# Loading the first two heads' weights as pairs in casting DMAs, in a decoder block on eight cores; and a wait of the gate stage moved to one PSUM bank

## The chip, the cores and the metric

The kernel runs as one program on all 8 cores of one Trainium2 chip (two dies of four cores). Each core works on half of one batch element's query blocks and does not exchange data with the others. The metric is the device time in microseconds of the slowest core. The result is the median of several runs.

## The reference, cut to what matters

Per batch element of 4096 positions by 1024 channels:

```
h = RMSNorm(x)
q, k, v, z_a, u, v_b, z_b, g_a, g_b = split(h @ W_in)       # 9 sections of 1024 columns
A = per-head RMSNorm(differential causal attention with ALiBi(q, k, v)) * 0.8 * SiLU(z_a)   # 8 heads of 128
B = GELU(u) * (W_s LN(GELU(v_b)) + b) * SiLU(z_b)
y = RMSNorm(x + (sigmoid(g_a) * (A @ W_a) + sigmoid(g_b) * (B @ W_b)) @ W_out)
```

The change touches how the columns of k, q and v for the first two heads reach the core, the order in which their projections are computed, and the point at which the first products of the v_b section may start.

## The kernel before, in words

**The first stage.** SyncE's queue (SP) loads x in 32 tiles of 128 rows (512 KB, rows of 4 KB) into ten buffers (`NX`, L582); from the eleventh on, tile t waits until tile t - 10 has been normalised (L581). ScalarE (ACT) squares and takes the root (L919, L927), VectorE (DVE) normalises into bf16 (L1067), TensorE (PE) transposes (L693), and DVE or ACT copies the transposed tile to `hT` (L1073, L933). Between the transposes PE computes the projections of the first two heads. A unit is one PSUM bank of 512 columns, made of eight quanta: K (units 0 to 7) and Q (8 to 11) at L737, V (12 to 19) at L743, so 20 units for a head and 40 in all. Units are computed in the order of `first_units` (L242), and `first_schedule` (L260) gives how many quanta follow the transposes of each tile: none up to tile 3, then up to 11, never past the units whose tiles have been transposed. PE issues all of that in one fixed order, so a unit that waits holds every transpose behind it. The banks 4 to 7 take the units in turn; ACT evicts the even ones (L942, L945), DVE the odd ones (L1084, L1087), also in a fixed order with the copies of the tiles.

In the kernel before, `first_units` lets the second head (p = 1) trail the first one by a group of four tiles: the three units of head 0 on the first group, then head 0 on group i and head 1 on group i - 1. This goes with the loads: the K, Q and V columns of head 0 come as three float32 loads of 512 B rows on SP's queue, between the x tiles (L587), and GpSimd (POOL) casts each (L640). After each cast POOL issues a casting load of the second head's 128 columns, also rows of 512 B in memory and 256 B in SBUF (L642). Later head pairs are loaded by `pair_weights` (L623): 256 columns, 1024 rows of 1 KB in memory and 512 B in SBUF for each of K, Q and V.
**Attention** (L748 to L825) goes over 8 heads in steps. PE mixes scores, products with V, and the units of later heads; at the end of the last head these units are 15 tiles of z_a, in bank 7, which DVE copies to `zraw` (L1080).

**The gate stage** (from L843) begins on PE once the last exponential is done and, in the kernel before, once DVE has made the last of the 15 z_a copies (L844). Then two small products ("rw", L849), then 32 units of the v_b section (L856), and so on. `psum_uses` (L275) deals out the banks in the order

```
    order, filled = [0, 1, 2, 3, 7, 4, 5, 6], [0] * 8
    units = [("rw", hf) for hf in range(2)]
    units += [("vb", hf, s) for hf in range(2) for s in range(NOWN)]
```

so that the rw products take banks 0 and 1, the first two v_b units banks 2 and 3, the third bank 7, and the seventh bank 0 again. A bank is used again only when its reader has emptied it (`ready`, L828). The reader of the rw banks is DVE at L1217, which stands in DVE's program behind the last out copies, the last pieces of the attention's output and 14 small operations of a reciprocal root (L1203 to L1206).

Of the kernel before, what the change touches and what calls it, by code (L numbers as in the profile page):

```python
# [14 lines left out]
D = 1024  # L15
# [3 lines left out]
NH = 8  # L19
# [222 lines left out]
def first_units():  # L242

    def of(p, i):
        kinds = (i, 8 + i, 12 + i) if i < 4 else (i, 12 + i)
        return [(p, u) for u in kinds]

    out = of(0, 0)  # L250
    for i in range(1, 8):
        out += of(0, i) + of(1, i - 1)
    return out + of(1, 7)

def group_of_unit(u):
# [42 lines left out]
def build_nc():  # L299
# [32 lines left out]
    def semaphore(name):  # L332
        return es.enter_context(nc.semaphore(name))

    with es:
# [27 lines left out]
        with es1:  # L363
            hT_oth = sbuf(es1, "hT_oth", [128, 8, NOWN * 128], BF16)
            tri01 = sbuf(es1, "tri01", [128, 128], F32)
            trim = sbuf(es1, "trim", [128, 256], BF16)
            bias = sbuf(es1, "bias", [128, NBIAS], F32)
            lamv = sbuf(es1, "lamv", [128, 4 * 64], F32)
            junkp = sbuf(es1, "junkp", [128, 64], F32)
            st0 = sbuf(es1, "st0", [128, 4 * NB], F32)  # L370
            V, KT, QT, wqkv, wQ, wK, wV = [], [], [], [], [], [], []

            def head_set(i):
                V.append(sbuf(es1, "V%d" % i, [128, NB, VW + 1], BF16))
                KT.append(sbuf(es1, "KT%d" % i, [128, SEQ], BF16))
                QT.append(sbuf(es1, "QT%d" % i, [128, NOWN * 128], BF16))

            head_set(0)
            P = [sbuf(es1, "P%d" % i, [128, 2, 512], BF16) for i in range(NP)]
            head_set(1)  # L380
            fo = [sbuf(es1, "fo%d" % i, [128, 8, VW], F32) for i in range(2)]
            fin = [sbuf(es1, "fin%d" % i, [128, 4, 128], F32) for i in range(2)]
            head_set(2)
            for b_ in range(2):
                wqkv.append(sbuf(es1, "wqkv%d" % b_, [128, 3, 8, 256], BF16))
                for i, w_ in enumerate((wQ, wK, wV)):
                    w_.append(wqkv[b_][:, i])
            rl = sbuf(es1, "rl", [128, 12], F32)

            xt = [o_n[:].rearrange("p s d -> p (s d)").bitcast(F32)[:, i * D:(i + 1) * D] for i in range(8)]
            xt += [fo[i][:].rearrange("p r e -> p (r e)")[:, 0:D] for i in range(2)]
            xs = [P[i][:].rearrange("p m n -> p (m n)") for i in range(NXS)]
            third = [KT[2][:].bitcast(F32)[:, 0:D], KT[2][:].bitcast(F32)[:, D:2 * D],
                     V[2][:].rearrange("p b e -> p (b e)").bitcast(F32)[:, 0:D]]
            wf = [x.rearrange("p (k c) -> p k c", k=8) for x in third]
            gbc = V[2][:].rearrange("p b e -> p (b e)").bitcast(F32)[:, D:2 * D]
            wst = fo[1][:].rearrange("p r e -> p (r e)")[:, 0:1024].rearrange("p (g t) -> p g t", g=8)
        with es2:  # L400
# [28 lines left out]
        s_x = [semaphore("s_x%d" % i) for i in range(NX)]  # L429
        s_wqkv = [[semaphore("s_w%s%d" % (c, i)) for c in "kqv"] for i in range(2)]  # L430
        s_wz = semaphore("s_wz")
        s_wf = [semaphore("s_wf%s" % c) for c in "kqv"]
        s_wc = semaphore("s_wc")
        s_second = [semaphore("s_second%s" % c) for c in "kqv"]
        s_wh = [semaphore("s_wh%d" % i) for i in range(NWB)]
        s_c2 = semaphore("s_c2")
        s_fg = semaphore("s_fg")
# [131 lines left out]
        def sp_program():  # L569
            e = nc.sync  # L570
            for t in range(NB):
                if t == 1:
                    e.dma_start(out=gbc, in_=ng_d[:].partition_broadcast(128)).then_inc(s_gbc, 16)
                    e.dma_start(out=ident[:], in_=ident_d[:, :]).then_inc(s_const, 16)
                if t == NX:
                    e.dma_start(out=sgc[:], in_=sgc_d[:, :]).then_inc(s_sgc, 16)
                    e.dma_start(out=lamv[:], in_=lam_d[:].partition_broadcast(128)).then_inc(s_lamv, 16)
                    e.dma_start(out=trim[:], in_=tri_d[:, :]).then_inc(s_mask_c, 16)
                    e.dma_start(out=bias[:], in_=bias_d[:, :]).then_inc(s_bias, 16)
                if t >= NX:  # L580
                    e.wait_ge(s_xs, t - NX + 1)  # L581
                e.dma_start(out=xt[t % NX], in_=x_d[t * 128:(t + 1) * 128, :]).then_inc(s_x[t % NX], 16)  # L582

                if t in (2, 4, 6):
                    i = t // 2 - 1
                    c0 = (C_K, C_Q, C_V)[i] + HEADS[0] * 128
                    e.dma_start(out=wf[i], in_=w_in_d[:, c0:c0 + 128].rearrange("(dc p) c -> p dc c", p=128)  # L587
                                ).then_inc(s_wf[i], 16)

            e.wait_ge(s_xs, NB - 2)
            e.dma_start(out=wst, in_=wst_d.rearrange("g s t -> s g t")).then_inc(s_c2, 16)
            e.dma_start(out=tri01[:], in_=tri01_d[:, :]).then_inc(s_c2, 16)
            e.dma_start(out=c3[:].rearrange("p g t -> p (g t)"), in_=bs_d[:].partition_broadcast(128)).then_inc(s_c2, 16)
            e.dma_start(out=lng[:], in_=lng_d[:, :]).then_inc(s_c2, 16)
            e.dma_start(out=lnb[:], in_=lnb_d[:, :]).then_inc(s_c2, 16)

            full(e, ("ya", NOWN - 1))
            for s in range(8):  # L600
                e.dma_start(out=xr[s], in_=x_d[s * 128:(s + 1) * 128, :]).then_inc(s_xr[s], 16)

            e.wait_ge(s_unit, 32)
            e.dma_start(out=fgb, in_=fg_d[:].partition_broadcast(128)).then_inc(s_fg, 16)

            full(e, ("y", 0, 1, 3, 3))
            for s in range(8, NOWN):
                e.dma_start(out=xr[s], in_=x_d[s * 128:(s + 1) * 128, :]).then_inc(s_xr[s], 16)
            for s in range(NOWN):
                for hf in range(2):  # L610
                    e.wait_ge(s_fo2, 2 * s + hf + 1)
                    e.dma_start(out=out_d[s * 128:(s + 1) * 128, hf * 512:(hf + 1) * 512],
                                in_=xr[s][:, hf * 512:(hf + 1) * 512]).then_inc(s_out, 16)
            e.wait_ge(s_out, 16 * 2 * NOWN)

        def pool_program():
            e = nc.gpsimd

            def v_ones(b_):  # L620
                e.memset(V[b_][:, :, 128:129], 1.0).then_inc(s_vones, 1)

            def pair_weights(pp):  # L623
                hp = HEADS[2 * pp] // 2
                for wt, c0, s_w in ((wK, C_K, 0), (wQ, C_Q, 1), (wV, C_V, 2)):
                    e.dma_start(out=wt[pp % 2][:], in_=w_in_d[:, c0 + hp * 256:c0 + (hp + 1) * 256].rearrange(
                        "(dc p) c -> p dc c", p=128)).then_inc(s_wqkv[pp % 2][s_w], 16)

            def gate_weights(n, ch):
                src, c0 = WSRC[n]  # L630
# [1 line left out]
                            in_=src[:, c0 + ch * 256:c0 + (ch + 1) * 256].rearrange(  # L632
                                "(dc p) c -> p dc c", p=128)).then_inc(s_wh[n % NWB], 16)

            v_ones(0)
            v_ones(1)
            for i, (wt, c0) in enumerate(((wK, C_K), (wQ, C_Q), (wV, C_V))):
                w0 = HEADS[0] % 2 * 128
                e.wait_ge(s_wf[i], 16)
                e.tensor_copy(out=wt[0][:, :, w0:w0 + 128], in_=wf[i]).then_inc(s_wc, 1)  # L640
                w0 = HEADS[1] % 2 * 128
                e.dma_start(out=wt[0][:, :, w0:w0 + 128],  # L642
                            in_=w_in_d[:, c0 + HEADS[1] * 128:c0 + HEADS[1] * 128 + 128].rearrange(
                                "(dc p) c -> p dc c", p=128)).then_inc(s_second[i], 16)

            e.wait_ge(s_x[(NB - 1) % NX], 16 * ((NB - 1) // NX + 1))
            pair_weights(1)
            e.wait_ge(s_xs, NB)
            e.wait_ge(s_wc, 3)
            v_ones(2)  # L650
            e.wait_ge(s_proj, 2 * NPROJ)
            pair_weights(2)
# [32 lines left out]
        def pe_program():  # L685
# [10 lines left out]
            def quantum(k, first=None):  # L696
# [26 lines left out]
                if q == 0 and u in (0, 8, 12):  # L723

                    i = {0: 0, 8: 1, 12: 2}[u]
                    if p == 0:
                        e.wait_ge(s_wc, i + 1)
                    elif p == 1:
                        e.wait_ge(s_second[i], 16)
                    elif p % 2 == 0:  # L730
                        e.wait_ge(s_wqkv[wi][i], 16 * (p // 4 + wi))
                if u < 12:
                    wt = wK[wi] if u < 8 else wQ[wi]
                    tg = u if u < 8 else u - 8
# [93 lines left out]
            def ready(key):  # L828
                b, used = USE[key]
                if used:  # L830
                    e.wait_ge(s_empty[b], used)
                elif 4 <= b < 7:
                    e.wait_ge(s_oc[b - 4], 4 * NH)
                return b

            def channel_major(key, wt, srcT, c4, tg):
# [4 lines left out]
                mm.then_inc(s_full[b], 1)  # L841

            e.wait_ge(s_exp, NSTEPS)  # L843
            e.wait_ge(s_pev, evicted(NH, NZ - 1))  # L844

            e.wait_ge(s_wsb, 1)
            for hf in range(2):
                b = ready(("rw", hf))
# [543 lines left out]
```

## Time and profile before

| | |
|---|---|
| median of 3 runs | 1219.56 us (1218.49 to 1220.71) |
| profiled execution | 1216.44 us, span of its slowest core 1215.3 us |
| spans of the 8 cores | 1206.4 to 1215.3 us |
| busy share of the span, core 0 | PE 95%, ACT 53%, DVE 47%, POOL 16% |
| DMA share in the first four slices of the span (30.4 us each) | 0.9, 0.9, 0.5, 0.4 |
| PE busy in the first three slices | 0.2, 0.6, 0.9 |

The profiled execution is one run of the program; the span of its slowest core is 1.1 us less than its time, which also holds what lies around the instructions. A busy share near 1 says that PE sets the time except where its slices are thin: the first two. Those are where the DMA engines are full.

### The profile page before, as it was taken

To read this page: it belongs to the slowest core of one execution; us is meant where nothing else is said; L and a number is where in the kernel's file an instruction comes from. 1 tells how busy PE (TensorE), PEld (TensorE's weight loads), DVE (VectorE), ACT (ScalarE), POOL (GpSimd) and SP (SyncE) were. 2 spreads that over 40 slices of the span, in tenths; PEclk is the share of its full clock that TensorE was granted. 3 is DMA by queue.
4 is the path that set the end of the run, shared out by engine and by line. 5 is a ranking of instruction groups with operands and counts; after the bars stand their busy time and mean duration, and the time that the engine had idled before them with its cause. 6 is when DMAs were issued, how large, how long until landed. Compare 5 with 4: busy or idle time off the path is not lost.

```text
span 1215.3 us, 27259 instructions; the slowest of 8 cores (1206.4 to 1215.3 us)
## 1 busy us (share of the span) xinstructions
PE 1150.9 (95%) x10098; PEld 679.2 (56%) x10098; DVE 570.2 (47%) x1022; ACT 646.3 (53%) x917; POOL 188.7 (16%) x268
## 2 busy tenths in 40 slices
PE   2699999999999999999999879999999999999997
PEld 1477567657567667658677434445554444444443
DVE  3586332532633533433556679723476222233377
ACT  3563688788688788787665523633323111111153
POOL 2000320420421321323213400100000010101000
PEclk9799999999999999999999999999999999999999
DMA  9954400000400000000200742432353050715024
GB/s 245 263 168 79 53 2 2 2 2 2 54 2 2 2 2 2 1 2 4 35 2 3 84 56 36 61 44 36 101 108 53 1 70 1 185 24 70 1 104 173
DMA packets 69390, 64.90 MB, mean 53 GB/s; under 512 B 5904, under 2 KB 58640, under 8 KB 69264
## 3 DMA queue, kind: packets, MB, share of 16 engines
q0 software_dynamic: 52000, 25.43, 16.4%
q1 hardware_dynamic: 17264, 37.73, 9.6%
q8 instruction: 86, 1.41, 0.5%
q14 instruction: 40, 0.33, 0.1%
HBM read 80.19 MB, written 8.39 MB: 73 GB/s over the span
## 4 chain that ended last, share of the span: by engine, by line
PE 87%; DVE 5%; DMA 4%; issue 2%; SPq 1%; ACT 0%; POOL 0%; DVEq 0%; ACTq 0%; POOLq 0%
PE psall L839 30%; PE psall L780 14%; PE psall L737 13%; PE psall L743 9%; PE psall L761 9%; PE psall L856 5%; PE psall L907 5%; DMA sb_wqkv<-w_in 3%; PE psall L716 1%; DMA sb_V<-w_in 1%; SPq L582 1%; DVE sb_o_n L1127 1%; DVE sb_fo L1102 1%; DVE sb_fin L1129 1%; PE psall L693 1%
## 5 line engine op out<-in xcount | busy, mean ns | idle before, releaser
L980 ACT ACTIVATE sb_P<-psall,sb_bias 128x1024 bf16<-128x1024 f32 (+2 forms) x480 | 434.7, 967 | 145.5 <-PE psall L761 145.4
L839 PE MATMUL psall<-sb_hT_own,sb_wh 128*128 128x512 bf16 x1160 | 268.6, 379 | 0.0
L780 PE MATMUL psall<-sb_V,sb_P 128*128 128x129 bf16 x3192 | 221.8, 220 | 11.3 <-DVE sb_fo L1102 8.2
L780 PEld LDWEIGHTS psall<-sb_V,sb_P 128*128 128x128 bf16 x3192 | 195.0, 98 | 52.0 <-issue 22.8
L671 POOL TENSOR_TENSOR sb_P<-sb_P,sb_trim 128x256 bf16<-128x256 bf16 x208 | 140.6, 701 | 417.6 <-ACT sb_P L980 417.2
L839 PEld LDWEIGHTS psall<-sb_hT_own,sb_wh 128*128 128x128 bf16 x1160 | 111.5, 98 | 125.8
L1012 ACT ACTIVATE sb_tA<-psall 128x512 bf16<-128x512 f32 x96 | 57.3, 597 | 219.4 <-PE psall L839 219.3
L761 PE MATMUL psall<-sb_QT,sb_KT 64*128 64x512 bf16 (+3 forms) x1272 | 135.4, 301 | 4.8 <-ACT sb_P L980 2.7
L737 PE MATMUL psall<-sb_hT_own,sb_wqkv 128*128 128x512 bf16 x512 | 129.7, 391 | 1.3 <-DVE sb_KT L1084 1.3
L1087 DVE CAST sb_V<-psall 128x512 bf16<-128x512 f32 x59 | 40.7, 690 | 141.9 <-PE psall L743 141.6
L761 PEld LDWEIGHTS psall<-sb_QT,sb_KT 64*128 64x128 bf16 x1272 | 49.7, 94 | 51.9 <-issue 24.8
L737 PEld LDWEIGHTS psall<-sb_hT_own,sb_wqkv 128*128 128x128 bf16 x512 | 45.4, 100 | 58.4 <-issue 20.2
L1084 DVE CAST sb_KT<-psall 128x512 bf16<-128x512 f32 x53 | 36.6, 690 | 80.4 <-PE psall L737 79.9
L743 PE MATMUL psall<-sb_wqkv,sb_hT_own 128*128 128x128 bf16 x1024 | 66.7, 219 | 0.6 <-DMA sb_wqkv<-w_in 0.4
L743 PE MATMUL psall<-sb_wqkv,sb_hT_oth 128*128 128x128 bf16 x1024 | 65.0, 219 | 0.5 <-DVE sb_V L1087 0.5
L743 PEld LDWEIGHTS psall<-sb_wqkv,sb_hT_own 128*128 128x128 bf16 x1024 | 58.1, 98 | 12.5 <-issue 11.1
L737 PE MATMUL psall<-sb_hT_oth,sb_wqkv 128*128 128x512 bf16 x256 | 64.5, 381 | 0.3 <-DVE sb_KT L1084 0.3
L743 PEld LDWEIGHTS psall<-sb_wqkv,sb_hT_oth 128*128 128x128 bf16 x1024 | 58.2, 98 | 10.1 <-issue 7.9
L1279 DVE TENSOR_TENSOR sb_Z<-sb_tA,psall 128x512 bf16<-128x512 bf16 x32 | 22.0, 688 | 87.9 <-ACT sb_tA L1012 87.9
L839 PE MATMUL psall<-sb_YB,sb_wh 128*128 128x512 bf16 x256 | 60.5, 379 | 0.0
L839 PE MATMUL psall<-sb_YA,sb_wh 128*128 128x512 bf16 x256 | 60.5, 379 | 0.0
L856 PE MATMUL psall<-sb_wh,sb_hT_own 128*128 128x512 bf16 x256 | 57.1, 387 | 0.0
(131 smaller groups left out, 1014.6 us busy)
## 6 DMA issues: line engine op xcount, KB each, us to landing
sb_o_n<-x SPq DMA_DIRECT2D x34, 512.0 KB, 10.6
sb_wh<-w_in POOLq DMA_DIRECT2D x24, 512.0 KB, 11.8
sb_wqkv<-w_in POOLq DMA_DIRECT2D x11, 512.0 KB, 7.7
sb_YA<-x SPq DMA_DIRECT2D x8, 512.0 KB, 9.3
out<-sb_o_n SPq DMA_DIRECT2D x16, 256.0 KB, 2.1
out<-sb_YA SPq DMA_DIRECT2D x16, 256.0 KB, 2.1
sb_fo<-x SPq DMA_DIRECT2D x6, 512.0 KB, 12.8
sb_wh<-w_a POOLq DMA_DIRECT2D x4, 512.0 KB, 6.7
```

Of the source, the lines that this page charges most:

```text
L671: e.tensor_tensor(out=blk, in0=blk, in1=msk.unsqueeze(1).to_broadcast([128, 2, 128]), op=ALU.mult).then_inc(s_mask, 1)
L737: mm = e.matmul(bank(b), lhsT=wt[:, q, w0:w0 + 128], rhs=ht[:, q, lo:lo + 512], start=(q == 0), stop=(q == 7))
L743: mm = e.matmul(bank(b)[:, b4 * 128:(b4 + 1) * 128], lhsT=ht[:, dc, lb * 128:(lb + 1) * 128], rhs=wV[wi][:, dc, w0:w0 + 128], start=(dc == ...
L761: mm = e.matmul(S[:, off:off + c1 - c0], lhsT=KT[p % 3][64 * m:64 * m + 64, bi * 128:(bi + 1) * 128], rhs=QT[p % 3][64 * m:64 * m + 64, G ...
L780: mm = e.matmul(reg, lhsT=P[n % NP][:, m, a:a + 128], rhs=V[p % 3][:, NOWN * which + j, 0:VW], start=first, stop=False, skip_group_check=True)
L839: mm = e.matmul(bank(b), lhsT=wt[:, dc, c4 * 128:(c4 + 1) * 128], rhs=srcT[:, dc, tg * 512:(tg + 1) * 512], start=(dc == 0), stop=(dc == 7))
L856: mm = e.matmul(bank(b), lhsT=hT_own[:, dc, s * 128:(s + 1) * 128], rhs=WB[hf][:, dc, :], start=(dc == 0), stop=(dc == 7))
L907: mm = e.matmul(bank(b), lhsT=MT[:, ec, s * 128:(s + 1) * 128], rhs=WB[hf][:, ec, :], start=(ec == 0), stop=(ec == 7))
L980: ex = e.activation(out=P[n % NP][:, :, a:b], in_=S[:, :, a:b], func=AF.Exp, scale=0.125, bias=bias[:, col:col + 1])
L1012: e.activation(out=tA[a % 2][:], in_=bank(b), func=func).then_inc(s_empty[b], 1)
L1084: e.tensor_copy(out=dst[p % 3][:, lo:lo + 512], in_=bank(b)).then_inc(s_pev, 1)
L1087: e.tensor_copy(out=V[p % 3][:, vg * 4:(vg + 1) * 4, 0:128], in_=bank(b).rearrange("p (b e) -> p b e", b=4)).then_inc(s_pev, 1)
```

## The change

It has two parts. First, `pair_weights` is cut into `head_weights`, one load of 256 columns for one of K, Q and V, and the first pair is loaded by it as well: K at once, Q when x tile 1 has landed, V when x tile 3 has landed, all casting on POOL's queue. The three float32 loads on SP, the three casts and the three loads of the second head go, with their semaphores. `first_units` now lists, for each group of tiles, head 0's units and then head 1's. Second, PE no longer waits for DVE's last z_a copy ahead of the gate stage, but at the first use of bank 7.

```
 def first_units():
-    out = of(0, 0)
-    for i in range(1, 8):
-        out += of(0, i) + of(1, i - 1)
-    return out + of(1, 7)
+    out = []
+    for i in range(8):
+        for p in range(2):
+            out += [(p, u) for u in ((i, 8 + i, 12 + i) if i < 4 else (i, 12 + i))]
+    return out
...
-                if t in (2, 4, 6):
-                    i = t // 2 - 1
-                    c0 = (C_K, C_Q, C_V)[i] + HEADS[0] * 128
-                    e.dma_start(out=wf[i], in_=w_in_d[:, c0:c0 + 128].rearrange("(dc p) c -> p dc c", p=128)
-                                ).then_inc(s_wf[i], 16)
...
+            def head_weights(pp, i):
+                hp = HEADS[2 * pp] // 2
+                wt, c0 = ((wK, C_K), (wQ, C_Q), (wV, C_V))[i]
+                e.dma_start(out=wt[pp % 2][:], in_=w_in_d[:, c0 + hp * 256:c0 + (hp + 1) * 256].rearrange(
+                    "(dc p) c -> p dc c", p=128)).then_inc(s_wqkv[pp % 2][i], 16)
...
+            head_weights(0, 0)
             v_ones(0)
             v_ones(1)
-            for i, (wt, c0) in enumerate(((wK, C_K), (wQ, C_Q), (wV, C_V))):
-                w0 = HEADS[0] % 2 * 128
-                e.wait_ge(s_wf[i], 16)
-                e.tensor_copy(out=wt[0][:, :, w0:w0 + 128], in_=wf[i]).then_inc(s_wc, 1)
-                w0 = HEADS[1] % 2 * 128
-                e.dma_start(out=wt[0][:, :, w0:w0 + 128],
-                            in_=w_in_d[:, c0 + HEADS[1] * 128:c0 + HEADS[1] * 128 + 128].rearrange(
-                                "(dc p) c -> p dc c", p=128)).then_inc(s_second[i], 16)
+            e.wait_ge(s_x[1], 16)
+            head_weights(0, 1)
+            e.wait_ge(s_x[3], 16)
+            head_weights(0, 2)
...
-                    if p == 0:
-                        e.wait_ge(s_wc, i + 1)
-                    elif p == 1:
-                        e.wait_ge(s_second[i], 16)
-                    elif p % 2 == 0:
-                        e.wait_ge(s_wqkv[wi][i], 16 * (p // 4 + wi))
+                    if p % 2 == 0:
+                        e.wait_ge(s_wqkv[wi][i], 16 * (p // 4 + 1))
...
                 elif 4 <= b < 7:
                     e.wait_ge(s_oc[b - 4], 4 * NH)
+                elif b == 7:
+                    e.wait_ge(s_pev, evicted(NH, NZ - 1))
                 return b
...
             e.wait_ge(s_exp, NSTEPS)
-            e.wait_ge(s_pev, evicted(NH, NZ - 1))
-
             e.wait_ge(s_wsb, 1)
```

The quanta done by the end of each tile's turn follow from `first_schedule`: before, 11, 22, 24, 24, 24, 35 for tiles 4 to 9; after, 11, 22, 33, 44, 48, 59.

## Rows read from the trace of the kernel before

**Rows 1.** The page's part 4, the chain that ended last, by engine

```profile
PE 87%; DVE 5%; DMA 4%; issue 2%; SPq 1%; ACT 0%; POOL 0%; DVEq 0%; ACTq 0%; POOLq 0%
```

**Rows 2.** Spans of two cores, then the first score products of cores 0 and 1

```profile
core 0: 1215.3 us, clock 0.989
core 1: 1206.4 us, clock 0.992
...
125.78 0.61 PE L761 MATMUL psall<-sb_QT,sb_KT 64*128 64x512 bf16 x4 [0.94 <-DVE sb_V L1087]
...
118.76 0.61 PE L761 MATMUL psall<-sb_QT,sb_KT 64*128 64x512 bf16 x4 [0.94 <-DVE sb_V L1087]
```

**Rows 3.** PE's timeline, core 0, first stage: start us, us, what, idle before

```profile
26.64 4.49 PE L737 MATMUL psall<-sb_hT_own,sb_wqkv 128*128 128x512 bf16 x11
...
35.72 0.61 PE L693 MATMUL psall<-sb_ident,sb_P 128*128 128x128 bf16 x8 [0.83 <-DVE sb_P L1067]
38.45 1.01 PE L693 MATMUL psall<-sb_ident,sb_P 128*128 128x128 bf16 x8 [2.12 <-DVE sb_P L1067]
47.10 1.01 PE L693 MATMUL psall<-sb_ident,sb_P 128*128 128x128 bf16 x8 [7.64 <-DVE sb_P L1067]
47.91 4.10 PE L737 MATMUL psall<-sb_hT_own,sb_wqkv 128*128 128x512 bf16 x11
```

**Rows 4.** ACT's timeline: the square of x tile 10

```profile
43.79 1.06 ACT L919 ACTIVATE sb_junk<-sb_o_n 128x1024 bf16<-128x1024 f32 x1 [8.75 <-DMA sb_o_n<-x]
```

**Rows 5.** The chain over the first stage: a transposition, a K unit, a V unit

```profile
111.63 0.45 PE psall L693 x8
...
114.30 1.73 PE psall L737 x8
116.03 1.79 PE psall L743 x32
```

**Rows 6.** DMA by queue from 38 to 49 us: packets, MB, share of 16 engines

```profile
q1 hardware_dynamic: 809, 2.90, 82.7%
q0 software_dynamic: 809, 0.20, 22.7%
```

**Rows 7.** The same from 882 to 884, then from 1052 to 1054 us

```profile
q1 hardware_dynamic: 167, 0.60, 80.4%
q0 software_dynamic: 167, 0.09, 30.8%
...
q1 hardware_dynamic: 109, 0.40, 61.4%
q0 software_dynamic: 112, 0.06, 27.0%
```

**Rows 8.** Second head's Q (POOL's timeline; us to landing), its V (chain)

```profile
21.29 0.88 POOL L642 DMA_DIRECT2D sb_wqkv<-w_in  x1
...
sb_wqkv<-w_in POOLq DMA_DIRECT2D x1, 256.0 KB, 25.1
...
28.94 31.02 DMA sb_wqkv<-w_in
```

**Rows 9.** POOL issues beside a busy q1; DMA by queue from 1046 to 1048 us

```profile
1042.34 1.76 POOL L631 DMA_DIRECT2D sb_wh<-w_b  x2 [51.75 <-PE psall L839]
...
q0 software_dynamic: 33, 0.02, 6.2%
```

**Rows 10.** PE's and DVE's timeline, core 0, where the gate stage begins

```profile
714.60 1.89 PE L716 MATMUL psall<-sb_hT_own,sb_wqkv 128*128 128x512 bf16 x8
719.59 0.59 PE L849 MATMUL psall<-sb_wsb,sb_ones 128*128 128x512 bf16 x2 [3.11 <-DVE sb_wqkv L1080]
...
718.65 0.69 DVE L1080 COPY sb_wqkv<-psall 128x512 f32<-128x512 f32 x1 [0.17 <-DVE sb_rl L1114]
...
729.47 2.04 DVE L1217 SCALAR_TENSOR_TENSOR sb_c<-psall,sb_lnb,sb_c 128x128 f32<-128x128 f32 x8
```

**Rows 11.** Windows, the same place: busy of PE, PEld, DVE, ACT, POOL; PEclk

```profile
720.00:722.00 2.00, 2.00 (x6) 0.70 (x5) 1.79 (x4) 0.00 (x0) 0.00 (x0) 0.52 0.00 0
```

More of the change, by code:

```diff
@@ L242, in first_units @@
 def first_units():
-    def of(p, i):
-        kinds = (i, 8 + i, 12 + i) if i < 4 else (i, 12 + i)
-        return [(p, u) for u in kinds]
-    out = of(0, 0)
-    for i in range(1, 8):
-        out += of(0, i) + of(1, i - 1)
-    return out + of(1, 7)
+    out = []
[3 more added lines that the diff above has]
+    return out
 def group_of_unit(u):
@@ L394, in build_nc @@
             xs = [P[i][:].rearrange("p m n -> p (m n)") for i in range(NXS)]
-            third = [KT[2][:].bitcast(F32)[:, 0:D], KT[2][:].bitcast(F32)[:, D:2 * D],
-                     V[2][:].rearrange("p b e -> p (b e)").bitcast(F32)[:, 0:D]]
-            wf = [x.rearrange("p (k c) -> p k c", k=8) for x in third]
             gbc = V[2][:].rearrange("p b e -> p (b e)").bitcast(F32)[:, D:2 * D]
@@ L431, in build_nc @@
         s_wz = semaphore("s_wz")
-        s_wf = [semaphore("s_wf%s" % c) for c in "kqv"]
-        s_wc = semaphore("s_wc")
-        s_second = [semaphore("s_second%s" % c) for c in "kqv"]
         s_wh = [semaphore("s_wh%d" % i) for i in range(NWB)]
@@ L621, in v_ones @@
                 e.memset(V[b_][:, :, 128:129], 1.0).then_inc(s_vones, 1)
+            def head_weights(pp, i):
[3 more added lines that the diff above has]
+                    "(dc p) c -> p dc c", p=128)).then_inc(s_wqkv[pp % 2][i], 16)
             def pair_weights(pp):
[L624 to L627, printed above, removed]
+                for i in range(3):
+                    head_weights(pp, i)
             def gate_weights(n, ch):
@@ L648, in pool_program @@
             e.wait_ge(s_xs, NB)
-            e.wait_ge(s_wc, 3)
             v_ones(2)
```

## The prediction

> **What bounds the kernel now.** I read the chain that ended last first: 87% of it is PE, 4% DMA [rows 1]. So a change pays only where PE stands idle. Next the cores: core 0 ends 8.9 us behind core 1, and its first score products start 7.0 us later [rows 2]. Most of the difference between cores is thus made in the first stage, and an end of that stage that moves by 1 us moves the span by about 1 us. Within the stage, PE's timeline shows the reason. PE has scattered work up to 39 us, idles 7.64 us ahead of the transposes of x tile 9 at 47.10, and then never stops until 124.84, 0.94 us ahead of the first scores [rows 2, 3]. The idle time ends when x tile 10 lands: ACT waits 8.75 us for it [rows 4], and the root of tile 9 stands behind that square in ACT's program. So the stage's end is the moment at which the loads let PE go for good, plus the work that PE then still has. In the gate stage the view to read is the two timelines side by side: PE idles 3.11 us for DVE's last z_a copy [rows 10].
>
> **Part one, the work on PE.** Nothing is removed from it: 40 units and 32 transposes stay. A K or Q unit takes 1.73 us, a V unit 1.79, a transposition 0.45 [rows 5]. At 47.10 PE has done 3 units and 9 transposes. Left are 22 x 1.73 + 15 x 1.79 + 23 x 0.45 = 75.3 us. The clock is at its lower level there (11 products take 4.10 us where 11 / 8 of a unit is 2.38, and the transposes 0.4 more), which costs 2.1. With a wait of 0.4 for the second head's V, which lands at 59.96 [rows 8], the sum is 47.1 + 77.8 = 124.9: the 124.84 of the trace.
>
> After the change the third unit in PE's order is head 0's V, at quantum 16, in the turn of tile 5. Its weights are now the last 64 of 192 packets on each engine's q0. Until they land PE can do two units and 6 transposes, however early they are done. From that moment T, PE has 22 x 1.73 + 16 x 1.79 + 26 x 0.45 = 78.4 us and again 2.1 for the clock, since it will have idled. The stage ends at T + 80.5, so **the change breaks even at T = 44.3 us**. Before, the first V was not at the back of a queue: it came on SP's queue among the x tiles.
>
> **When does V land?** The x tiles and the weights share the DMA engines. From 38 to 49 us both queues moved 809 packets: one each in turn, 4 KB of x against 512 B of weights [rows 6]. With 1 KB rows, as the change has them, the counts are again alike, 167 and 167, then 109 and 112 [rows 7]. So weights come at the pace of x packets, as long as q1 has any. The 64 packets per engine of the second head's V came between 21.29 + 25.1 = 46.39 (Q's landing) and 59.96: 13.57 us, 212 ns a pair on the engine that ends last [rows 8]. A 1 KB packet takes 30.8% x 32 us / 167 = 59 ns, a 512 B one 22.7% x 176 us / 809 = 49 ns [rows 6, 7], so I take 222 ns. K's load is the first thing that POOL issues, at about 1 us. Beside a busy q1 the packets of a casting load start late: issued at 1042.34, only 33 had moved by 1048 [rows 9]. I take 4.6 us, so q0 starts at 5.6. Then 192 pairs x 222 ns = 42.6 us, **T = 48.2**. q1 will have had a start of a dozen packets by then (an estimate, at the 180 ns that a 4 KB packet takes in [rows 6]). It is also held: while PE stands at the V unit, DVE stands at the copy of tile 6, no more than 8 tiles are normalised, and SP may issue x tiles 0 to 17 only. These are 144 packets per engine, with norm_g, the identity and four small constants 192. So the last dozen weight packets have no partner and take some 60 ns, 2 us less: 46.2. I take 47.5, between the two and nearer to the row with both queues, as the constants' small packets gain nothing that I can see. The bounds: 192 ns a pair (167 pairs in 2 us) gives 42.5, 294 ns (109 pairs in 2 us) gives 62 if it lasted, which it can't for long [rows 7]; 240 ns gives 51.7. The stage ends at 47.5 + 80.5 = 128.0, **3.2 us later**, with ends of -1.8 and +7.4, and further ones thinly held.
>
> The rest of part one. The three casts on POOL and SP's three issues go; both stood beside waits for data, so nothing. POOL is never late: Q and V are issued when tiles 1 and 3 land, long before q0 gets to them. The DMA engines lose packets: 6144 of 512 B become 3072 of 1 KB, and at 49 and 59 ns on 16 engines that is 18.8 us against 11.3. This gain of 7.5 us is real; it is spent on having the V of both heads, and 8 x tiles more than before, in front of PE's third unit. The second head trails no more, so at the stage's end 4 units are left after tile 31 where there were 6; PE has the same work in both. In the turn of tile 28 there are 0 quanta where there were 7, and tile 29 may come 0 to 0.6 us late: 0. The weights of the second pair shift with the x tiles and aren't used before attention.
>
> **A rule against the trace.** The trace has one row of weights per packet of x [rows 6, 7]. The Trainium skill (DMA: Bandwidth & Descriptors, Queues, rings and completion order) says that an engine changes between queues at packets which hold several descriptors, typically 9 to 17. By that rule the weights would get as many bytes as x or more, and V would come soon; what that would be worth is the first rival.
>
> **Part two, the gate stage.** The wait goes to bank 7, the fifth in order. PE's z_a unit ends at 716.3, so the two rw products (0.43 us) and the first v_b units can start there instead of at 719.59, and by the third unit the copy of 718.65 is done: 3.2 us gained on PE [rows 10]. But the seventh v_b unit takes bank 0, which DVE empties at L1217. That row starts at 729.47 and its first four operations end at 730.5. DVE is busy with its own work until then, and nothing that PE does earlier brings it forward. PE reaches this point at 716.4 + 0.43 + 6 x 1.73 = 727.2 and idles 3.4 us. Before, it got there at 719.59 + 0.43 + 10.38 + 1.7 = 732.1, where 1.7 is what the lower clock cost after the idle 3.11 us (0.52 granted [rows 11]). So 1.5 us would be left. Does the clock fall in the new gap? After 0.83 us of idle time 8 transposes took 0.61 us, after 2.12 us 1.01 [rows 3], and after 3.11 us the clock fell. I expect it to fall after 3.4 as well and to cost 1.7 again: net **+0.2 us**. If it stays up, -1.5; if bank 0 didn't bind, -4.9.
>
> **Sum**: +3.2 + 0.2 = +3.4 us. Against the profiled execution that is 1216.44 + 3.4 = 1219.8. The median of the runs lies 3.1 above it, so I forecast a median of 1223.0. A measurement of this kernel can tell about 0.2%, 2.4 us, from no change.
>
> **Rivals.**
> 1. *The weights come first (faster).* If q0 gets more than one row per x packet, say four, the 192 rows need 48 turns of 180 + 4 x 59 ns, 20 us, and V lands at 26. PE then waits for x tile 4 (about 30 us), has 40 units and 28 transposes, 70.1 + 12.6 + 2.1 us, and ends at 115: -10 us, 1210. It decides from T below 41. For it: such turns are what a queue of small rows would want, and T falls too if x is held earlier. Against: three stretches with equal counts [rows 6, 7]. Chance 0.12.
> 2. *The two effects meet (no change).* V lands between 42 and 46, because the saved packet time is had in full, or the clock holds in the gate stage and pays 1.5 us. Then -2.4 to +2.4, 1219.5. For it: the 192 ns stretch, and other cores than core 0, which are faster. Against: in the first stage both cores of each pair stream, and 212 ns is the measured pace there. Chance 0.27.
> 3. *V lands far later (over 52).* The engine that ends last lags by more once the constants come between: +8 us or more, 1228 to 1232. Chance 0.08.
> 4. My forecast, T from 46 to 52, +2.4 to +8: chance 0.53.
>
> Faster 0.12, within 0.2% 0.27, slower 0.61. The range 1216.5 to 1230.0 leaves out the first rival and the far end of the third.
>
> **What would show it.** In the changed kernel's trace: q0 and q1 with equal packet counts from about 6 us on; an idle of PE for Q's weights near 25 to 34 us and one for V's that ends at 47.5 (L743 released by the weights' DMA); PE solid from there, with first scores at 129; every later landmark shifted by that. At the gate stage: no idle before L849, one of about 3.4 us before the seventh v_b unit released by DVE L1217, and a granted clock below 1 right after. The prediction is wrong if V lands before 44, if PE waits for nothing there, or if the shift of the first scores isn't found in the spans.

## The result, and the profile after

The changed kernel takes 1226.56 us (median of 4 runs) against 1219.49 us before, and the ratio is 1.0048, with a 95% interval of 1.0029 to 1.0066: 5.9 us slower, between 3.5 and 8.0. One of the four runs was disturbed (1277.45 us); here and below the medians keep such runs and the ratios leave them out, so that the two can disagree by 1 to 2 us. The other three are 1223.96, 1225.57 and 1227.55, and a fifth on record is 1224.45. The forecast was 1223.0, or +3.4 us.

The profiled execution took 1223.96 us with a span of 1222.8, on core 2. Core 0 has the same span, so its rows can be set beside those of before. The chain by engine, where before was [rows 1]:

```profile
PE 86%; DVE 6%; DMA 4%; issue 3%; ACT 0%; DVEq 0%; SPq 0%; POOL 0%; ACTq 0%; POOLq 0%
```

It looks the same, since a stage that ends 7 us later is half a percent of a chain. PE's timeline shows where the 7 us went. Core 2, first stage (start us, us, what, idle before and its releaser), where core 0 before was [rows 3]:

```profile
25.60 3.29 PE L718 MATMUL psall<-sb_hT_own,sb_wqkv 128*128 128x512 bf16 x8
35.78 0.58 PE L718 MATMUL psall<-sb_hT_own,sb_wqkv 128*128 128x512 bf16 x1 [6.89 <-DMA sb_wqkv<-w_in]
...
50.19 2.72 PE L724 MATMUL psall<-sb_wqkv,sb_hT_own 128*128 128x128 bf16 x24 [10.69 <-DMA sb_wqkv<-w_in]
52.70 1.06 PE L678 MATMUL psall<-sb_ident,sb_P 128*128 128x128 bf16 x8
...
116.30 0.61 PE L678 MATMUL psall<-sb_ident,sb_P 128*128 128x128 bf16 x8 [0.51 <-DVE sb_P L1048]
117.06 1.67 PE L718 MATMUL psall<-sb_hT_oth,sb_wqkv 128*128 128x512 bf16 x7 [0.16 <-ACT sb_hT_oth L914]
...
132.90 0.61 PE L742 MATMUL psall<-sb_QT,sb_KT 64*128 64x512 bf16 x4 [0.94 <-DVE sb_V L1068]
```

K's unit runs at 25.6, then PE idles 6.9 us for Q's weights and 10.7 us for V's, its third unit. Before, its longest idle time was 7.64 us, for an x tile. First scores on core 2 come at 132.90 where they came at 126.31, on core 0 at 133.07 where they came at 125.78 [rows 2]: 6.6 and 7.3 us of the spans' 7.6 and 7.5. The three rows that follow are POOL's issues of Q and V, and V's weights in the chain:

```profile
13.14 0.88 POOL L611 DMA_DIRECT2D sb_wqkv<-w_in  x1 [10.17 <-DMA sb_o_n<-x]
17.20 0.87 POOL L611 DMA_DIRECT2D sb_wqkv<-w_in  x1 [3.18 <-DMA sb_o_n<-x]
```

```profile
17.20 32.86 DMA sb_wqkv<-w_in
```

V's load is in flight for 32.86 us; no x tile holds PE up any more. The DMA queues of core 2 (packets, MB, share of 16 engines), from 15 to 19 us and from 22 to 25 us, where before was [rows 6]:

```profile
q1 hardware_dynamic: 291, 1.07, 79.2%
q0 software_dynamic: 231, 0.12, 24.8%
...
q1 hardware_dynamic: 229, 0.84, 77.7%
q0 software_dynamic: 230, 0.12, 32.3%
```

One weight row for one x packet, as the trace of before had it. From 15 to 19 us q0 gets less on this core and others, but not on core 0 (289 rows for 288 packets); the likely reason is that on some engines K's rows were through and Q's had not begun, which no row here shows. Equal counts alone would also fit turns of many rows on both queues. Short stretches tell the two apart. From 22.2 to 22.4 us on core 2:

```profile
q1 hardware_dynamic: 15, 0.06, 86.1%
q0 software_dynamic: 15, 0.01, 45.6%
```

At the 180 ns of an x packet, 0.2 us is about one pair on each of the 16 engines. In the fifteen stretches of 0.2 us from 22 to 25 us the two counts lie between 13 and 18 and are never more than 3 apart. With turns of nine rows on each side an engine would be at one queue or the other in so short a time, and the counts would differ by some 7 (an estimate, from 180 and 59 ns a packet and engines out of step). So the turns are of one row, or nearly.

The start of the gate stage on core 0, where before was [rows 10]: PE, then DVE.

```profile
721.82 1.89 PE L701 MATMUL psall<-sb_hT_own,sb_wqkv 128*128 128x512 bf16 x8
723.55 0.59 PE L830 MATMUL psall<-sb_wsb,sb_ones 128*128 128x512 bf16 x2
723.98 10.52 PE L837 MATMUL psall<-sb_wh,sb_hT_own 128*128 128x512 bf16 x48
737.84 2.55 PE L837 MATMUL psall<-sb_wh,sb_hT_own 128*128 128x512 bf16 x7 [3.34 <-DVE sb_c L1198]
...
725.87 0.69 DVE L1061 COPY sb_wqkv<-psall 128x512 f32<-128x512 f32 x1 [0.17 <-DVE sb_rl L1095]
736.70 2.03 DVE L1198 SCALAR_TENSOR_TENSOR sb_c<-psall,sb_lnb,sb_c 128x128 f32<-128x128 f32 x8
```

The 3.11 us of idle time ahead of the rw products are gone. In their place stand 3.34 us ahead of the seventh v_b unit, released by DVE's read of the rw bank, 48 products later; all eight cores show 3.34 there. On core 2 the gap ends at 737.85, and the window behind it has a granted clock of 0.60 (the last three numbers are clock, DMA share and GB/s), as the one of before had 0.52 [rows 11]:

```profile
738.00:740.00 2.00, 2.00 (x7) 0.78 (x6) 1.90 (x6) 0.00 (x0) 0.00 (x0) 0.60 0.00 0
```

### The profile page after: what moved, and what is told of

Its sections match the earlier page's. It is cut to its first block, busy times and chain, and to the rows that moved or that the text cites. A ratio compares the mean times of both kernels' runs of the same rounds, so it can differ in the third digit from the quotient of the medians.

```text
span 1222.8 us, 27125 instructions; the slowest of 8 cores (1217.4 to 1222.8 us)
## 1 busy us (share of the span) xinstructions
PE 1140.7 (93%) x9975; PEld 680.4 (56%) x10098; DVE 569.7 (47%) x1022; ACT 646.1 (53%) x917; POOL 185.0 (15%) x265
## 4 chain that ended last, share of the span: by engine, by line
PE 86%; DVE 6%; DMA 4%; issue 3%; ACT 0%; DVEq 0%; SPq 0%; POOL 0%; ACTq 0%; POOLq 0%
PE psall L822 29%; PE psall L761 13%; PE psall L718 13%; PE psall L724 10%; PE psall L742 9%; PE psall L888 4%; PE psall L837 4%; DMA sb_wqkv<-w_in 3%; PE psall L701 2%; DMA sb_o_n<-x 1%; PE psall L678 1%; DVE sb_fo L1083 1%; DVE sb_o_n L1108 1%; DVE sb_fin L1110 1%; DVE sb_ss_all L1113 1%
## 5 line engine op out<-in xcount | busy, mean ns | idle before, releaser
L761 PE MATMUL psall<-sb_V,sb_P 128*128 128x129 bf16 x3192 | 221.4, 220 | 11.6 <-DVE sb_fo L1083 8.5
L761 PEld LDWEIGHTS psall<-sb_V,sb_P 128*128 128x128 bf16 x3192 | 194.7, 98 | 51.7 <-issue 22.5
L718 PE MATMUL psall<-sb_hT_own,sb_wqkv 128*128 128x512 bf16 x474 | 120.3, 386 | 12.1 <-DMA sb_wqkv<-w_in 6.9
L724 PE MATMUL psall<-sb_wqkv,sb_hT_own 128*128 128x128 bf16 x1024 | 68.5, 222 | 10.8 <-DMA sb_wqkv<-w_in 10.7
L742 PEld LDWEIGHTS psall<-sb_QT,sb_KT 64*128 64x128 bf16 x1272 | 49.7, 94 | 51.9 <-issue 25.1
L718 PE MATMUL psall<-sb_hT_oth,sb_wqkv 128*128 128x512 bf16 x227 | 59.9, 380 | 3.6 <-issue 2.5
```

What stands on the lines that cost most here:

```text
L718: mm = e.matmul(bank(b), lhsT=wt[:, q, w0:w0 + 128], rhs=ht[:, q, lo:lo + 512], start=(q == 0), stop=(q == 7))
L724: mm = e.matmul(bank(b)[:, b4 * 128:(b4 + 1) * 128], lhsT=ht[:, dc, lb * 128:(lb + 1) * 128], rhs=wV[wi][:, dc, w0:w0 + 128], start=(dc == ...
L742: mm = e.matmul(S[:, off:off + c1 - c0], lhsT=KT[p % 3][64 * m:64 * m + 64, bi * 128:(bi + 1) * 128], rhs=QT[p % 3][64 * m:64 * m + 64, G ...
L761: mm = e.matmul(reg, lhsT=P[n % NP][:, m, a:a + 128], rhs=V[p % 3][:, NOWN * which + j, 0:VW], start=first, stop=False, skip_group_check=True)
```

## The experiments

Twelve kernels ran. Ratios are against the kernel before, with their 95% intervals.

| kernel | median, us | ratio | interval |
|---|---|---|---|
| gate part only | 1218.54 | 1.0000 | 0.9983 to 1.0016 |
| loads and order only | 1223.72 | 1.0042 | 1.0026 to 1.0059 |
| order by kind | 1221.27 | 1.0016 | 1.0001 to 1.0030 |
| new loads, old order | 1230.55 | 1.0086 | 1.0060 to 1.0113 |
| x in 2 KB rows | 1218.95 | 0.9992 | 0.9972 to 1.0013 |
| x in 2 KB rows, weights at once | 1212.31 | 0.9931 | 0.9905 to 0.9957 |
| x held from tile 6 | 1214.32 | 0.9966 | 0.9950 to 0.9982 |
| rw products late (on the kernel before) | 1214.47 | 0.9968 | 0.9950 to 0.9986 |
| x held from tile 8, rw late | 1205.97 | 0.9886 | 0.9863 to 0.9909 |
| the same, weights at once | 1208.40 | 0.9902 | 0.9880 to 0.9924 |
| from tile 7, weights at once, rw late | 1208.29 | 0.9902 | 0.9881 to 0.9923 |

The twelfth kernel, x held from tile 8 with the gate stage as in the changed kernel, has no ratio: only two of its four runs can be compared, 1210.65 and 1213.11 us, with a median of 1219.22 before.

### The two parts alone

The kernel before with the gate's edit:

```
-            e.wait_ge(s_pev, evicted(NH, NZ - 1))
...
+                elif b == 7:
+                    e.wait_ge(s_pev, evicted(NH, NZ - 1))
```

> The kernel before with only the second part: PE no longer waits for the last z_a copy ahead of the gate stage. My theory: PE starts the gate stage 3.1 us earlier and then waits 3.3 us for DVE's L1217-like operation (the first reader of the rw banks) before its seventh v_b unit, the clock falls there instead, and the time is the same as before, 1219.5 us +- 1 (+0.2 forecast). Rival, the clock's price falls away: -1.5 us. Rival, the wait was the cost: -3 to -5 us.

Measured: 1.0000. On core 4, PE's gate stage:

```profile
714.76 0.59 PE L849 MATMUL psall<-sb_wsb,sb_ones 128*128 128x512 bf16 x2
715.19 10.52 PE L856 MATMUL psall<-sb_wh,sb_hT_own 128*128 128x512 bf16 x47
729.05 16.31 PE L856 MATMUL psall<-sb_wh,sb_hT_own 128*128 128x512 bf16 x66 [3.34 <-DVE sb_c L1217]
```

The window from 730 to 732 us has the lower clock, exactly 0.50:

```profile
730.00:732.00 2.00, 2.00 (x6) 0.76 (x5) 1.90 (x4) 0.00 (x0) 0.00 (x0) 0.50 0.00 0
```

So the wait was moved and not removed, on all eight cores (3.33 or 3.34 us), and the lower clock moved with it. It is the trace that shows this: the time's interval is 2 us to each side and could not tell +0.2 from the rival's -1.5. The changed kernel without the gate's edit:

> The changed kernel with the gate stage's wait back in its old place, so the first part alone. My theory: it carries the whole loss, +5 to +7 us against before; first scores on the slowest core near 133 us as in the changed kernel. Rival, the gate part shares in the loss: 1 to 3 us less than the changed kernel.

Measured: 1.0042, inside the interval of the whole change. First scores came at 127.2 to 131.4 us, on no core at the 133 that I had written; V landed at 45.4 to 49.7 in this execution. The loss is the first part's, within the 2 us or so that these intervals leave.

### How the end of the stage hangs on V's landing

The changed kernel with its units ordered by kind within a group:

```
-    for i in range(8):
-        for p in range(2):
-            out += [(p, u) for u in ((i, 8 + i, 12 + i) if i < 4 else (i, 12 + i))]
+    for i in range(8):
+        for u in ((i, 8 + i, 12 + i) if i < 4 else (i, 12 + i)):
+            out += [(p, u) for p in range(2)]
```

> The changed kernel with its units in the order K of both heads, Q of both, V of both within a group, so that V's weights are needed at the fifth unit and not at the third. My theory: V still lands near 50 us, PE has two more units (2 x 1.73 us) behind it by then, and the first scores come 3.5 us earlier than in the changed kernel, the time likewise: about +2 to +3 us against before. Rival, the stage is bound by the arrival of the x tiles and not by V: no difference to the changed kernel.

And the old order of units with the new loads:

> The changed kernel with the old order of units (the second head one group behind), the new loads kept. My theory: the loads and not the order make the loss, V is the third unit in both orders; the first scores come within 1 us of the changed kernel's, time +5 to +7 us against before. Rival, the group-by-group order costs (its tail without products after tile 28): 1 to 3 us less than the changed kernel.

Every kernel has eight cores, and V lands at another time on each. That gives a test of the sum "T + a constant". From PE's timeline of every core, the start of the first V product (T) and of the first scores:

| kernel | T on the 8 cores | scores minus T |
|---|---|---|
| changed kernel | 46.4 to 50.4 | 81.6 to 82.9 |
| loads and order only | 45.4 to 49.7 | 81.4 to 82.7 |
| order by kind | 46.2 to 51.5 | 77.6 to 79.0 |
| new loads, old order | 47.2 to 49.1 | 86.7 to 89.4 |
| x in 2 KB rows | 37.1 to 44.7 | 81.7 to 82.9 |

In the changed kernel the work left behind V is the same on all cores within 1.3 us, though V's landing differs by 4. Two more units done ahead of it (order by kind) take 4 us off, where 3.5 were expected, and the kernel is 3 to 4 us faster than with the changed order, and 2 us slower than before, just clear of its interval. The x tiles bind nothing here: V lands as late as ever and the stage ends sooner.

The old order missed what I expected: I had written "within 1 us of the changed kernel's" scores, and they are 5 us later; the time is 10.5 us above before by the ratio, not 5 to 7. Core 0 of that kernel, PE around V's landing:

```profile
48.49 2.72 PE L727 MATMUL psall<-sb_wqkv,sb_hT_own 128*128 128x128 bf16 x24 [12.23 <-DMA sb_wqkv<-w_in]
51.01 1.06 PE L681 MATMUL psall<-sb_ident,sb_P 128*128 128x128 bf16 x8
51.86 1.03 PE L727 MATMUL psall<-sb_wqkv,sb_hT_own 128*128 128x128 bf16 x8
52.71 0.62 PE L681 MATMUL psall<-sb_ident,sb_P 128*128 128x128 bf16 x8
55.24 0.61 PE L681 MATMUL psall<-sb_ident,sb_P 128*128 128x128 bf16 x8 [1.91 <-DVE sb_P L1051]
57.37 1.01 PE L681 MATMUL psall<-sb_ident,sb_P 128*128 128x128 bf16 x8 [1.52 <-DVE sb_P L1051]
58.18 4.90 PE L721 MATMUL psall<-sb_hT_own,sb_wqkv 128*128 128x512 bf16 x11
```

The old schedule allows 24 quanta up to tile 8. Once V is there, PE has nothing between the transposes of tiles 7, 8 and 9 and waits for DVE's normalisation twice; then the clock is down again (11 products in 4.90 us). The new order has 48 quanta by tile 8 and fills this place. So the two halves of the first part pull apart: the loads lose more than the change does, and the order gives some 5 us of it back. That DVE's waits and the clock make up the 5 us is read from this timeline; no run takes them apart.

### The turns of the two queues

Each x tile in two loads of 512 columns, so that a packet of x is 2 KB (the waits for x tiles on POOL and ACT then count to 32 where they counted to 16):

```
-                e.dma_start(out=xt[t % NX], in_=x_d[t * 128:(t + 1) * 128, :]).then_inc(s_x[t % NX], 16)
+                for hf in range(2):
+                    e.dma_start(out=xt[t % NX][:, hf * 512:(hf + 1) * 512],
+                                in_=x_d[t * 128:(t + 1) * 128, hf * 512:(hf + 1) * 512]).then_inc(s_x[t % NX], 16)
```

> The changed kernel with each x tile loaded in two DMAs of 2 KB rows on SP's queue. My theory (one weight row per x packet): each turn moves half as much x, a pair takes about 150 ns, V's 192 packets are through at about 35 us instead of 50, PE starts for good then, and the first scores come some 12 us earlier than in the changed kernel; the time is 4 to 8 us below before. Rival (what counts is the bytes that lie ahead, not the turns): V lands near 50 us as before and the time stays at +5 us.

V landed at 37 to 45 us: earlier than 50, but not at 35, and the time is that of the kernel before and not below it. The packet counts of core 4 say why. From 16 to 20 us, and from 25 to 30 us:

```profile
q1 hardware_dynamic: 679, 1.23, 100.9%
q0 software_dynamic: 4, 0.00, 0.4%
...
q1 hardware_dynamic: 558, 0.91, 57.8%
q0 software_dynamic: 560, 0.29, 45.0%
```

The turns are one for one again. But POOL issues Q only when x tile 1 is in, at 15.32 us on this core, when K's rows are nearly through (52 packets from 14 to 16 us), and q0 stands all but empty for 4 us while x fills the engines. The hole is in five cores: they moved 0 to 49 rows in these 4 us and had V at 42.9 to 44.7 us, the other three moved 193 to 261 and had it at 37.1 to 41.9. Without that hole:

```
             head_weights(0, 0)
+            head_weights(0, 1)
+            head_weights(0, 2)
             v_ones(0)
             v_ones(1)
-            e.wait_ge(s_x[1], 32)
-            head_weights(0, 1)
-            e.wait_ge(s_x[3], 32)
-            head_weights(0, 2)
```

> The changed kernel with x in 2 KB rows, and K, Q and V issued one behind the other at the start, not at x tiles 1 and 3. With 2 KB rows alone V came at 38 to 45 us, not at 35: Q was issued at 15.3 us, when K's rows were through, and q0 moved 4 packets from 16 to 20 us. My theory: with that hole gone the 192 turns of about 150 ns end at 34 to 37 us on all cores, PE's V unit starts there, first scores near 118 to 120 us, time 3 to 6 us below before. Rival (turns are not the price, V comes when the bytes ahead are through): V no earlier than 42 us, time as with 2 KB rows alone.

Measured: 6.7 us below before by the medians, 8.4 by the ratio (5.2 to 11.6), where 3 to 6 were expected. On the five cores where PE still waits for V, it starts at 35.2 to 38.3 us (core 7 first, core 6 last), and first scores come at 114.1 to 121.8. From 16 to 20 us q0 moved 441 rows beside 443 x packets, on the slowest core of this kernel:

```profile
q1 hardware_dynamic: 443, 0.81, 67.2%
q0 software_dynamic: 441, 0.23, 42.2%
```

That is 145 ns a pair, for the 150 of the theory and the 222 of 4 KB packets. The same weights, between smaller turns of x, come some 12 us sooner. Two edits are in this, since the weights are also issued at once, and no run has that with 4 KB rows. In the changed kernel it could have given little: from 15 to 19 us q0 moved at most 120 rows less than q1 did packets (core 5), which is some seven turns or 1.7 us (an estimate). With 2 KB rows alone V already came 6 to 9 us sooner, so the rival that counts the bytes ahead of V fails.

### Giving the weights the engines

SP's loads of x wait for head 0's V weights, from tile 8 (as here) or from tile 6:

```
                 if t >= NX:
                     e.wait_ge(s_xs, t - NX + 1)
+                if t == 8:
+                    e.wait_ge(s_wqkv[0][2], 16)
```

> The changed kernel, but SP issues x tile 6 and the later ones only when V's weights have landed. My theory: with q1 empty the weights come at full pace, V lands near 25 us; tiles 6 and 7 come a few us late, then PE runs through, first scores near 112 to 116 us, the time 10 to 14 us below before. Rival (the DMA engines' total load is what binds the first stage, in whatever order): first scores stay at 125 us or later, time at or above before.

> As the kernel that holds x from tile 6, but from tile 8. My theory: V lands near 29 us, no tile comes late after it, first scores near 112 us, the time 12 to 15 us below before, like the hold from tile 6 within 3 us. Rival (total load binds): at or above before.

Held from tile 6: 0.9966, about 4 us below before, not 10 to 14. V lands at 27 to 30 us instead of 25, SP issues tile 6 only then, and tile 6 is late. PE of core 0:

```profile
24.86 3.89 PE L720 MATMUL psall<-sb_hT_own,sb_wqkv 128*128 128x512 bf16 x10
39.00 1.01 PE L680 MATMUL psall<-sb_ident,sb_P 128*128 128x128 bf16 x8 [10.25 <-DVE sb_P L1050]
```

The wait for V has become one of 10.25 us for x. First scores are at 118.0 to 123.3. Held from tile 8 they are at 115.0 to 121.1, and the two runs that can be compared are 6 and 9 us below before, not 12 to 15. With q1 empty, from 25 to 30 us, the weights go at 1640 rows in 5 us (core 2):

```profile
q0 software_dynamic: 1640, 0.82, 124.8%
q1 hardware_dynamic: 1, 0.00, 0.0%
```

That is 49 ns a row on each engine instead of 225. The 112 us that I expected for the first scores were too few. PE of the same core, behind V, and ACT ahead of the eviction that PE waits for:

```profile
38.14 0.38 PE L720 MATMUL psall<-sb_hT_own,sb_wqkv 128*128 128x512 bf16 x1 [1.61 <-ACT sb_KT L925]
39.48 0.61 PE L680 MATMUL psall<-sb_ident,sb_P 128*128 128x128 bf16 x8 [0.96 <-DVE sb_P L1050]
...
47.58 0.61 PE L680 MATMUL psall<-sb_ident,sb_P 128*128 128x128 bf16 x8 [3.75 <-DVE sb_P L1050]
...
35.76 1.06 ACT L902 ACTIVATE sb_junk<-sb_fo 128x1024 bf16<-128x1024 f32 x1 [7.41 <-DMA sb_fo<-x]
...
36.99 0.57 ACT L925 ACTIVATE sb_KT<-psall 128x512 bf16<-128x512 f32 x1
```

The held tiles come late for ACT, whose evictions of units stand behind its squares of x tiles, and PE waits for a bank (ACT L925) and then for normalised tiles. The rival, that the total load of the DMA engines binds the stage, is refuted by the earlier scores, but part of it is true: what is taken from x comes back as waits for x.

### The gate stage without the hidden reader

On the kernel before, with the gate's edit, and the rw products behind the sixth v_b unit, in banks 5 and 6:

```
-    units = [("rw", hf) for hf in range(2)]
-    units += [("vb", hf, s) for hf in range(2) for s in range(NOWN)]
+    units = [("vb", hf, s) for hf in range(2) for s in range(NOWN)]
+    units[6:6] = [("rw", hf) for hf in range(2)]
...
                 for s in range(NOWN):
+                    if hf == 0 and s == 6:
+                        e.wait_ge(s_wsb, 1)
+                        for h2 in range(2):
+                            b = ready(("rw", h2))
+                            e.matmul(bank(b), lhsT=ones[:], rhs=wsb[:, 4 * h2:4 * h2 + 4, :], start=True, stop=True
+                                     ).then_inc(s_full[b], 1)
```

> The kernel before with the gate stage's wait at bank 7 and the two rw products after the sixth v_b unit, in banks 5 and 6, so that no v_b unit waits for DVE's read of them. My theory: PE neither idles the 3.1 us nor pays 1.7 us for the lower clock: 4.5 to 5 us below before (1214.6). Rival (another reader, ScalarE with its table load or bank 5's late emptying, takes the gap's place): 0 to -2 us.

Measured: 1214.47 against 1219.22, 4.75 us less by the medians; by the ratio 3.9 us, between 1.7 and 6.1. The slowest core, PE:

```profile
717.17 10.52 PE L857 MATMUL psall<-sb_wh,sb_hT_own 128*128 128x512 bf16 x47
727.53 0.59 PE L853 MATMUL psall<-sb_wsb,sb_ones 128*128 128x512 bf16 x2
727.96 32.32 PE L857 MATMUL psall<-sb_wh,sb_hT_own 128*128 128x512 bf16 x146
```

No idle time there on any core and no slow products, as the theory has it. The forecast 3.2 + 1.7 = 4.9 us for what bank 0 hid lies inside the interval; the interval is too wide to confirm the sum to better than 2 us.

### The version that beats both

The first is the changed kernel with the hold above at tile 8 and the gate stage's units ordered as in the rw kernel. The second also issues head 0's Q and V weights without POOL's waits for x tiles 1 and 3, and the third holds from tile 7 in place of 8:

```
-                if t == 8:
+                if t == 7:
```

> The changed kernel with x held from tile 8 until V has landed, and the rw products behind the sixth v_b unit. The two gains are in different stages and should add up: first scores at 115 to 121 us as with the hold alone, and 4.8 us less in the gate stage; 1207 to 1209 us. Rival (the gate gain depends on what came before): 1211 or more.

> As b1, and K, Q and V issued at once at the start. The bytes ahead of V are the same, so V lands at about the same 30 us or up to 2 us sooner, and the time is within 2 us of b1's. Rival (q0's restarts cost time with the hold as well): 3 us or more less than b1.

> As b2, held from tile 7. V lands some 2 us sooner, tile 7 comes later; the time within 2 us of b2's.

Measured: 1205.97, 1208.40 and 1208.29 us. The gains of the two stages add up as far as these runs can tell (6 to 9 us for the hold, 4 to 5 for the rw products); the first kernel is 13 us below before and some 20 below the changed kernel. Issuing all weights at once changes nothing that can be told once x is held (the three intervals overlap).

## Why the prediction went as it did

- **The bound, and that a core's stage end moves its span.** It held on the two slowest cores: on 0 and 2 the scores moved by 7.3 and 6.6 us and the spans by 7.5 and 7.6. On the others the scores moved by 4.8 to 13.1 us and the spans by 6.0 to 13.2, each pair within 2 us except on cores 6 (8.3 and 12.7) and 7 (4.8 and 7.9).
- **V in the third place, at the end of q0, one row per turn.** This was the step that gave the sign. It held: equal counts in the trace after, down to stretches of 0.2 us, and the two kernels with 2 KB rows, where a pair takes 145 ns once q0 has no hole. The pace of the last 64 pairs was taken as 222 ns; Q landed at 13.14 + 22.5 = 35.6 us and V at 50.06, 225 ns.
- **T itself was mis-sized**, 47.5 for 50.2 on the slowest core. The term that failed is the 192 pairs at one pace from 5.6 us on. K landed at 1.57 + 21.2 = 22.8 us, where the sum has 5.6 + 14.2 = 19.8. Taken over all engines the sum was right by then: on core 2 q0 began only between 6.5 and 7 us, but had moved 1011 packets by 19.8, where the sum has 1024. But a load lands when its last engine is done: when K landed, q0 had moved 1230 packets, so other engines were well into Q's rows. The tail of a dozen cheap packets that I took off did not come either: from 45 us to V's landing q1 moved 277 packets beside q0's 149. The upper value of the same step, 48.2, was the better one. V on the eight cores: 46.4 to 50.4.
- **The work behind T**: 80.5 was forecast to the last product, and core 2 has 132.90 - 0.94 - 50.19 = 81.8. Of the 1.3 us, 0.3 to 0.7 is the lower clock, which lasted longer (24 V products in 2.5 us for 1.34, 8 transposes and then 8 V products in 0.85 each for 0.45, 8 K products in 2.17 for 1.73: 2.4 us for my 2.1, or 2.8 with the short pauses between them). Another 0.7 is the turn of tile 28 without quanta (idle times of 0.51 and 0.16 us), which I had between 0 and 0.6 and booked at 0.
- **The order of units** I left without a price. The old order with the new loads shows one: some 5 us in favour of the new order, in which PE has work between the transposes once V is in.
- **The gate stage**: forecast +0.2. The gap moved from 3.11 to 3.34 us ahead of the seventh unit, the clock fell, the time of that part alone is 1.0000. Both mechanisms, bank 0's reader and the clock after 3.34 us of idle time, are as written. For a bank 0 that doesn't bind I had named 4.9 us; the late rw products gave 3.9 by the ratio (1.7 to 6.1), 4.75 by the medians.
- **Rivals.** The one in which the weights come first rested on turns of several rows. The Trainium skill (DMA: Bandwidth & Descriptors, Queues, rings and completion order) has packets of several descriptors between two turns. With four weight rows a turn against one of x, as that rival took them, V would have landed near 26 us. For these loads the measurement decides for one row a turn, 229 packets against 230, and the short stretches above. The rival of a V over 52 us did not come either.

In the profiled executions the time grew by 7.5 us (1223.96 for 1216.44) where the sum had 3.4. Of the 4.1 missing, T has 2.7 (50.2 for 47.5) and the work behind it 1.3. By the ratio the change is 5.9 us, 2.5 more than forecast and inside the stated range. The forecast median, 1223.0, is 3.6 us below the measured one and 1.0 to 4.6 below the runs that the ratio rests on.

## What to carry to other kernels

When two queues feed the same DMA engines, count packets and not bytes: in these kernels a load of many small rows moved at the pace of the other queue's packets, and 192 rows an engine between 4 KB packets landed at 50 us; at the 49 ns a row measured with the other queue empty they would take some 10 us (an estimate). Ask what the first instruction in an in-order engine's program waits for, and give that load the engines, by holding the other queue or by making its packets smaller. And before a wait is removed, follow the buffers one round further: the next use of the same bank may wait for the same engine, and an idle time moved is not one saved.

## What the runs showed of the hardware

Three things I had not expected. A casting load issued beside a busy queue may leave a hole: with x in 2 KB rows, Q was issued at 15.32 us on core 4 and q0 moved 4 packets from 16 to 20, then 93 from 20 to 22. Rows of 2 KB cost x nothing that PE would notice, although SP issues twice as many loads: the work from V's landing to the first scores is 81.7 to 82.9 us with them and 81.6 to 82.9 with 4 KB rows. And the rates of one load differ widely over the cores of one execution: with 2 KB rows alone V's weights landed between 37.1 and 44.7 us. The hole goes with most of it, as the eight cores above show; why core 2, with 261 rows moved in that time, had V at 41.9 and core 0, with 255, at 37.1, no run here tells.
